# Convolution stage of a two-layer decoder trunk: two groups of block 1 ahead of the first bias sums, output and statistics sums behind later groups, modulation sums from block 7 on

## The diff under test

Three things move, and none is added or taken away. The bias sums of blocks 0 and 1 come after the first two groups of block 1 (before: after block 0); the output sums of token tile 1 go 1, 2, 2, 3 to blocks 17 to 20 (before: 2, 2, 2, 2), an output sum always behind the last groups of its block, and statistics sums one group later than before, two of them behind the last; and VectorE's modulation sums begin in block 7, with 12 of them by block 10 (before: 8), and fewer in blocks 17, 18 and 24.

```diff
-REDUCES = {8: 2, 9: 3, 10: 3, 12: 4, 13: 4, 15: 3, 16: 3, 17: 4, 18: 4, 19: 4, 20: 3, 22: 3, 23: 3, 24: 3, 25: 2}
+REDUCES = {7: 1, 8: 3, 9: 4, 10: 4, 12: 4, 13: 4, 15: 3, 16: 3, 17: 2, 18: 3, 19: 4, 20: 3, 22: 3, 23: 3, 24: 2, 25: 2}
 OUTS = {11: (0, 0, 3), 12: (0, 3, 6), 13: (0, 6, 8), 25: (2, 0, 3), 26: (2, 3, 6), 27: (2, 6, 8)}
-OUTS.update({17 + i: (1, 2 * i, 2 * i + 2) for i in range(4)})
+OUTS.update({17: (1, 0, 1), 18: (1, 1, 3), 19: (1, 3, 5), 20: (1, 5, 8)})
...
                 outs = list(range(*OUTS[k][1:])) if k in OUTS else []
-                if 1 <= k < 8:
+                if 2 <= k < 8:
                     prep_a(j)
...
                     i.then_inc(s_g[gi], 1)
-                    if gi > 0 and outs:
+                    if outs and gi >= 4 - len(outs):
                         out_a(OUTS[k][0], outs.pop(0))
-                    if gi < len(sums):
-                        stats(sums[gi][0], [sums[gi][1]], sq)
-                if k == 0:
-                    prep_a(0)
+                    if gi > 0:
+                        for no, c in sums[gi - 1:gi if gi < 3 else 4]:
+                            stats(no, [c], sq)
+                    if k == 1 and gi == 1:
+                        prep_a(0)
+                        prep_a(1)
```

## The computation

```python
def short_conv_layer(x, c, mod_w, mod_b, norm_g, w_in, conv_w, w_out):   # x (8, 2048, 1024)
    shift, scale, gate = modulation(c, mod_w, mod_b, 3)                  # silu(c) @ w + b, split
    h = modulated_norm(x, norm_g, shift, scale)                          # rmsnorm(x, g) * (1 + scale) + shift
    proj = h @ w_in                                                      # 1024 -> 4 * 1024
    b_gate, c_gate, u, z = jnp.split(proj, 4, axis=-1)
    y = b_gate * causal_dwconv(c_gate * u, conv_w)                       # 3 taps
    y = y * jax.nn.silu(z)
    return x + gate[:, None, :] * (y @ w_out)
...
# then one stick-breaking attention layer (16 heads of 64) on its own modulated norm, K and V from
# another one, its output product, and a last rmsnorm
```

## The kernel as it stood

| | |
|---|---|
| time, median of 2 | 1077.12 us (1076.72 to 1077.53) |
| the profiled execution's own time | 1076.86 us |
| its span, slowest core (core 3) | 1075.3 us (cores 1069.2 to 1075.3) |
| busy share, whole span | PE 89%, DVE 84%, ACT 72%, POOL 9% |
| 40 to 60 us | PE 12.23, DVE 12.40 of 20 us, granted clock 0.83, DMA share 0.93 |
| 60 to 80 us | PE 20.00, DVE 10.24, clock 1.00, DMA 1.01 |
| 80 to 100 us | PE 19.23, DVE 7.54, clock 1.00, DMA 1.02 |
| 100 to 120 us | PE 20.00, DVE 13.31, clock 1.00, DMA 0.84 |
| 120 to 140 us | PE 20.00, DVE 19.51, clock 1.00, DMA 1.02 |
| 180 to 200 us | PE 19.46, DVE 19.78, clock 1.00, DMA 0.54 |
| 200 to 220 us | PE 18.18, DVE 17.13, clock 0.91, DMA 0.79 |
| 320 to 340 us | PE 17.84, DVE 17.33, clock 1.00, DMA 0.00 |

### Its profile

How to read it: one execution, slowest core, us unless ns; L and a number is a source line. 1 busy time by engine, 2 the same in 40 slices (tenths; PEclk the granted TensorE clock), 3 DMA queues, 4 the chain that set the end, 5 groups by cost and what they waited for, 6 DMA issues and landing times.

```text
span 1075.3 us, 19293 instructions; the slowest of 8 cores (1069.2 to 1075.3 us)
## 1 busy us (share of the span) xinstructions
PE 956.5 (89%) x6112; PEld 407.3 (38%) x6112; DVE 907.8 (84%) x1532; ACT 778.7 (72%) x935; POOL 99.3 (9%) x111
## 2 busy tenths in 40 slices
PE   1399999999999979989989989989999999999976
PEld 0145444344444434334334334334334344433322
DVE  1744868889858669999999999999999999899996
ACT  3046344245445359999999999999999999899973
POOL 0121311211354000000000000000000000000000
PEclk9989999999999999999999999999999999999999
DMA  9999953752430012020020020020020022000113
GB/s 233 262 196 219 177 188 118 236 176 84 112 61 1 1 20 41 1 40 1 2 40 1 1 41 2 1 40 2 2 40 2 1 41 20 2 1 1 79 79 157
DMA packets 20466, 73.13 MB, mean 68 GB/s; under 512 B 4240, under 2 KB 4240, under 8 KB 19472
## 3 DMA queue, kind: packets, MB, share of 16 engines
q1 hardware_dynamic: 11088, 48.83, 13.7%
q0 software_dynamic: 9280, 23.07, 12.9%
HBM read 84.47 MB, written 8.39 MB: 86 GB/s over the span
## 4 chain that ended last, share of the span: by engine, by line
PE 53%; issue 13%; ACT 13%; DVE 12%; DMA 7%; DVEq 0%; ACTq 0%; SPq 0%; POOL 0%; POOLq 0%
PE ps L684 14%; PE ps L646 10%; PE ps L591 5%; ACT scratch_sb L909 5%; PE ps L734 4%; PE ps L725 4%; DMA xT_sb<-modT 4%; ACT scratch_sb L894 3%; PE ps L752 3%; PE ps L713 3%; PE ps L597 3%; DMA scratch_sb<-wA 3%; PE ps L655 2%; PE ps L758 2%; DVE scratch_sb L1145 2%
## 5 line engine op out<-in xcount | busy, mean ns | idle before, releaser
L909 ACT ACTIVATE scratch_sb<-ps 128x2048 bf16<-128x2048 f32 (+1 forms) x160 | 275.2, 1720 | 32.0 <-PE ps L758 23.1
L646 PE MATMUL ps<-xn_sb,wch_sb 128*128 128x512 bf16 x768 | 184.2, 383 | 15.1 <-DVE scratch_sb L1012 6.3
L1139 DVE TENSOR_TENSOR scratch_sb<-scratch_sb 128x2048 bf16<-128x2048 bf16 (+1 forms) x160 | 177.6, 1110 | 4.4 <-ACT scratch_sb L894 4.2
L684 PE MATMUL ps<-xn_sb,scratch_sb 128*128 128x512 bf16 x768 | 174.7, 379 | 0.0
L894 ACT ACTIVATE scratch_sb<-ps 128x1024 bf16<-128x1024 f32 (+1 forms) x160 | 152.0, 950 | 13.3 <-PE ps L734 12.5
L899 ACT ACTIVATE scratch_sb<-scratch_sb 128x1024 bf16<-128x1024 bf16 (+1 forms) x160 | 158.2, 989 | 0.0
L1123 DVE TENSOR_SCALAR scratch_sb<-scratch_sb 128x2048 bf16<-128x2048 bf16 (+1 forms) x160 | 101.3, 633 | 26.3 <-ACT scratch_sb L909 25.6
L646 PEld LDWEIGHTS ps<-xn_sb,wch_sb 128*128 128x128 bf16 x768 | 73.3, 98 | 111.5 <-issue 33.1
L684 PEld LDWEIGHTS ps<-xn_sb,scratch_sb 128*128 128x128 bf16 x768 | 74.6, 98 | 88.3
L1145 DVE TENSOR_TENSOR scratch_sb<-scratch_sb 128x1024 bf16<-128x1024 bf16 (+1 forms) x160 | 100.6, 629 | 0.3
L752 PE MATMUL ps<-scratch_sb 64*128 64x512 bf16 (+1 forms) x640 | 91.1, 363 | 10.9 <-ACT scratch_sb L909 10.7
(11 more groups left out here) (92 smaller groups left out, 1131.8 us busy)
## 6 DMA issues: line engine op xcount, KB each, us to landing
xn_sb<-modT SPq DMA_DIRECT2D x48, 512.0 KB, 5.9
xT_sb<-modT SPq DMA_DIRECT2D x16, 512.0 KB, 14.2
wch_sb<-wB POOLq DMA_DIRECT2D x16, 512.0 KB, 7.0
scratch_sb<-wA POOLq DMA_DIRECT2D x12, 512.0 KB, 23.6
outT<-xT_sb SPq DMA_DIRECT2D x3, 2048.0 KB, 6.5
xT_sb<-xT SPq DMA_DIRECT2D x2, 2048.0 KB, 13.5
wch_sb<-wA POOLq DMA_DIRECT2D x4, 512.0 KB, 15.0
xT_sb<-xT SPq DMA_DIRECT2D x2, 1024.0 KB, 12.2
```

The lines of the kernel that those rows point to most:

```text
L646: m = e.matmul(bank(t), lhsT=wch[:, buf, kc, g * 128:(g + 1) * 128], rhs=xn[:, t.tt, kc, :], start=(kc == 0), stop=(kc == 7))
L684: i = e.matmul(ps[:, (4 * k + gi) % 6, :], lhsT=WCH(j)[:, kc, g * 128:(g + 1) * 128], rhs=xn[:, tt, kc, :], start=(kc == 0), stop=(kc == 7))
L909: e.activation(out=Xb[:, u % NX, :, :, c0:TT].rearrange("p a b c -> p (a b) c"), in_=ps[:, 0:4, c0:TT], func=AF.Exp, scale=0.125).then_inc ...
L1139: e.tensor_tensor(out=Xs, in0=Xs, in1=Pb[:, s % 2, None, :, c0s:TT].to_broadcast([128, 2, 2, TT - c0s]), op=ALU.mult).then_inc(s_A, 1)
```

## On the chip

New time over old: 1.0042, so close to no change.

The changed kernel takes 1081.08 us (median of 11 runs) where the kernel before, timed beside it, takes 1076.55 us (median of 10). The ratio of the two is 1.0042, 95% interval 1.0031 to 1.0054: about 4.5 us slower. The medians in this document are over all executions of a kernel; in some executions of any of them the cores of one or both dies show a lower granted clock and the time is some per cent longer, and the ratios leave those out. The profiled execution has a span of 1080.8 us (cores 1069.8 to 1080.8).

A forecast was written before the change was run, and what follows sets the result against it. TensorE's path was taken to bound the convolution stage, as it is busy nearly throughout from 60 us. Terms -8.0 + 6.3 - 0.3 = -2 us gave 1075.0 us, 8 times in 10 between 1070.0 and 1080.0.

The forecast's parts named there:

- gains of 8.3 us: Convolution stage: about 8 us from waits removed in later blocks, plus 0.3 us at the head.
- a loss of 6.3 us: First output sums: second output sum's wait grows about 4.8 us, plus 1.5 us for matmuls at half clock.
- the gains in the later blocks: Block 17's wait and slow stretch, and three waits for ScalarE's squares, go: about 8 us gained.
- Head: Blocks 1 to 4: TensorE's gain at block 1 is stood out at block 4's weights; 0 to 0.5 us gained.
- Its case for 1071 us: Head: block 4's weights land earlier with the earlier gates, giving 1071 us; no chance given.
- The loss at the first output sums: Blocks 7 to 10: four more modulation sums on VectorE delay the bias sum and first addition; 6.3 us with half clock.
- the forecast's own warning: Block 10: modulation weight chunks 24 to 27 land late, the wait grows another 4 us; part of the 1080 us case.
- My 1.5 us: First output sums: cost added for matmuls at half clock behind the longer wait.
- 4.1 us in block 17: Block 17: the output sums' 2.4 us wait and the slow stretch of about 1.7 us behind it both go.
- three waits on ScalarE's squares: Later blocks: statistics sums' waits, 3.9 us together, fit behind one more group of 1.73 us and go.
- the return of such waits in front of the attention: Before the attention: removed waits return partly, with late chunks in block 10, giving 1080 us; no chance given.
- the two reasons given: Block 17: its wait goes because VectorE has two sums fewer there and the output sum comes two groups later.

## Review

### Why the prediction was wrong

The forecast was a gain of 2 us, to 1075.0 us, as the difference of gains of 8.3 us and a loss of 6.3 us. It came out 4.5 us worse, at 1081.08 us. The loss was named rightly and put 1.5 us too small; the gains in the later blocks were put at 8 us and came to 3.9 us, mostly because waits that were taken out came back at the next wait for VectorE. With a sum of two near-equal terms that decided the sign.

**The main cause.** The change gives VectorE four more modulation sums of 1.21 us each before it comes to block 11. There TensorE's second output sum waits for VectorE's addition of the first, because all output sums share one bank. VectorE had hardly a gap between 120 and 140 us (19.51 of 20 us busy), so the four sums push the addition back by their full length: TensorE waits 5.42 us where it waited 0.46 us, and then runs at half clock. On the mean of eight cores the way from the first to the third output sum grows from 7.54 to 15.37 us, +7.8 us. With the same four sums done just behind the first addition, everything else as in the change, that way takes 7.70 us and the kernel 1071.40 us against 1074.93 us (ratio 0.9976, interval 0.9963 to 0.9989); the change itself has 1.0042.

**Head: no gain, as forecast.** Two groups of block 1 now run while the shift sums are made, and the bias sums of block 2 begin 3.3 us earlier on the mean of eight cores. But the weights of block 4 arrive when the DMA engines have brought them, and TensorE waits up to 3.65 us for them where it waited 0.77 us on the slowest core before. Behind this wait TensorE's clock fell on five of eight cores, on one before; on the mean of the cores the bias sums of block 5 begin at 90.08 us, before at 90.03 us. With this part alone the kernel took 1074.82 us against 1074.93 us (ratio 0.9996, interval 0.9984 to 1.0007). The forecast said 0 to 0.5 us of gain and had not counted the clock. Its case for 1071 us, that these weights land earlier, did not come: where TensorE waited for them they came at 79.4 to 82.3 us, before at 81.5 and 83.2 us.

**The loss at the first output sums: right in kind, 1.5 us too small.** The wait grew by 5.4 us on the mean of the cores (0.47 to 5.88 us), forecast about 4.8 us. Part of the rest is the forecast's own warning that the chunks for these sums might land after VectorE wants them: it stood for them 0.34 to 1.86 us on the eight cores (mean 1.17 us), not 4 us, and not at all before. Another part is one sum that took 2.25 us in place of 1.21 us on the slowest core, whose reason is open. The half clock behind it cost 2.4 us (from the second output sum to the third 5.87 us, before 3.45 us), forecast 1.5 us. The Trainium skill, page "TensorE: Matmul & The Clock Gate", section "Part 1: The HAM clock gate", gives the clock gate that follows TensorE's own activity two states, 1.2 GHz and 2.4 GHz. The trace agrees: the granted clock was 0.50 of 2.4 GHz behind the wait and 1.00 before it, and six matmuls took 2.77 us in the slow stretch and 1.46 us outside it, eight 3.08 and 1.89 us, with the switch inside the eight. My 1.5 us rested on block 17, where the wait is shorter. The forecast let the delay act through the gate's bias sum, whose result the addition needs. It acts through VectorE's order of work, which was tried: with the bias sum 10 us ahead of the addition TensorE waited 5.55 us, and the ratio was 1.0054.

**The later gains: this step failed.** They were put at 8 us: 4.1 us in block 17 and 3.9 us for three waits on ScalarE's squares. From the third output sum to the first attention scores the kernel gained 3.9 us (237.4 to 233.5 us, mean of eight cores), about 3.2 us in blocks 17 to 20, 0.4 us from the squares and 0.3 us around block 25. The forecast had named the return of such waits in front of the attention only as a way to be wrong.

- Block 17 to 20: about 3.2 us came. The wait of 2.4 us went on all cores, but the 1.7 us of half clock behind it could go only where it had been, on three of the eight cores; I had taken the slowest core for all. Of the two reasons given, two sums fewer in block 17 does not act on that wait: VectorE makes the addition that is waited for ahead of that block's sums, and with the fewer sums alone the wait stayed at 2.38 us. With the later order alone, the other reason, it went, but a wait of 1.47 us stood one block on, that of block 25 grew from 1.0 to 3.0 us, and the way to the attention was only 0.5 us shorter. So the gain needs both parts together.
- Squares: about 0.4 us of the 3.9 us came. The waits did go (three of 1.81, 1.15 and 1.01 us became one of 0.61 us), but a few microseconds on TensorE waits for VectorE, and there it stood longer by nearly as much. With the statistics sums put back to their old places the changed kernel took 1080.01 us against 1076.18 us, ratio 1.0038 where the change has 1.0042; from the third output sum to the first scores it took 233.9 us, with them moved 233.5 us.

The end of the convolution stage shows how such a gain is paid back. VectorE's timeline before, in block 29 and behind block 31:

```profile
328.06 1.51 DVE L1099 TENSOR_TENSOR scratch_sb<-scratch_sb 128x512 bf16<-128x512 f32 x1 [0.17 <-DVE scratch_sb L1092]
...
345.73 0.15 DVE L982 COPY scratch_sb<-ps 128x4 f32<-128x4 f32 x1
```

and the same two instructions after, with TensorE's instructions around them:

```profile
336.10 1.51 DVE L1101 TENSOR_TENSOR scratch_sb<-scratch_sb 128x512 bf16<-128x512 f32 x1 [0.17 <-DVE scratch_sb L1094]
...
347.94 0.94 PE L634 MATMUL ps<-derb_sb,wch_sb 128*128 128x1 bf16 x32
...
353.76 0.15 DVE L984 COPY scratch_sb<-ps 128x4 f32<-128x4 f32 x1
...
354.25 0.59 PE L591 MATMUL ps<-scratch_sb,wo_sb 128*128 128x512 bf16 x2 [1.45 <-DVE scratch_sb L985]
```

VectorE needs 345.73 - 328.06 = 17.67 us before and 353.76 - 336.10 = 17.66 us after: VectorE's chain of work sets the pace there, and TensorE's earlier work does not shorten it. TensorE reached the attention's bias sums behind block 31 (L634) 1.7 us sooner after those behind block 28 and then stood 1.45 us for their copies. On the mean of eight cores the stretch between the two is 1.73 us shorter and the one from there to the first scores 1.71 us longer.

**What stays open.** That the interplay of the fewer sums with the later order makes the 3.2 us is read from the traces of four cores each of two kernels, not from a ratio of times. What in the stretch from block 25 to block 28 costs 0.6 us more was only read from the traces: two of eight cores ran at half clock behind waits of 2.1 and 2.2 us. How much of the 1.5 us that the loss was put too small is the late chunks and how much the slow sum was not separated by a run.

### What to carry to other kernels

Before work is moved to an earlier place on an engine, look at what that engine gates in the same stretch: here four movable sums of 1.21 us cost 7 us ahead of one small addition and 0.2 us right behind it. Taking out a wait of the busiest engine is a gain only if the engine that it waits for next is not already the later one: follow the chain to that next wait and see whether what ends it has moved. Look in the program too: work that stands behind the awaited instruction in its engine's order cannot shorten the wait by becoming less. When a forecast is the difference of two terms of 6 and 8 us, its sign is known only if the difference is larger than the errors of both (here 1.5 and 4.1 us against 2 us); give the terms ranges of their own first.

### What the runs showed of the hardware

TensorE's fall to half clock was not set by the length of the wait alone. Behind the wait for the weights of block 4, before and after the change, the stretch to block 5 took 10.1 to 11.0 us in place of 8.6 us on cores that had waited 1.54, 1.72, 2.70, 3.45, 3.64 and 3.65 us, and stayed at 8.6 us on cores that had waited 0.77, 1.75 and 2.50 us, and with the head's part of the change alone on one that had waited 3.08 us. In block 17 before, eight cores waited 2.36 to 2.38 us and three of them fell: their granted clock from 199 to 206 us was 0.76 to 0.79, that of core 1, which did not fall, 1.00. A fall cost 1.6 to 2.4 us behind the wait for the weights and 1.7 us in block 17, and whether it came differed between cores of one execution.
